# Two gathered rows per unit of the gate phases instead of one

## What was changed

In each unit of the gate phase VectorE makes two takes between its one-hot tile and its weighing where it made one, so 64 takes of a layer lie in the phase and not 32. The takes after it are renumbered (`to`), and the points counted in takes or chunks behind the phase move: the first weighing (`WEIGH_AT`, start and step in takes after the phase), the two gelus that ScalarE does for the gathered tiles (`GELU1_AT`, in chunks behind the phase, and the unit of the phase at which the first one is done).

```diff
-WEIGH_AT = ((50, 8), (32, 8))
+WEIGH_AT = ((46, 8), (30, 8))
...
-GELU1_AT = (26, 27)
+GELU1_AT = (22, 24)
@@ second_hot (ScalarE)
                 for u in range(UNITS_G):
-                    if u == SLOTS - G0_AT[L] + 1:
+                    if u == (SLOTS - G0_AT[L]) // 2 + 1:
                         gelus(L, 0)
@@ window_gates (VectorE)
                     if u < UNITS_G:
                         first_hot(L, u)
                     if u > 0:
-                        beside(u - 1)
+                        beside(2 * u - 2)
+                        beside(2 * u - 1)
                     if u < UNITS_G:
                         first_hot_gates(u)
                     if u > 0:
@@ experts (VectorE)
-                to = G0_AT[L] + UNITS_G
+                to = G0_AT[L] + 2 * UNITS_G
                 window_gates(L, lambda u: take(L, G0_AT[L] + u))
```

## What the kernel has to compute

```python
def block(args):                      # 128 tokens at a time
    xb, ib, gb = args
    ub = jnp.take(u, ib, axis=0)
    vb = jnp.take(v, ib, axis=0)
    act = jax.nn.gelu(jnp.einsum('td,ted->te', xb, ub))
    return jnp.einsum('te,ted->td', gb * act, vb)
```

## Where the time went without the edit

| | |
|---|---|
| median of 3 runs | 3507.13 us (3506.7 to 3512.7) |
| profiled execution, its own time | 3506.72 us |
| its span | 3504.9 us |
| PE busy | 2960.4 us, 84% |
| VectorE (DVE) busy | 2194.5 us, 63% |
| GpSimd (POOL) busy | 1274.5 us, 36% |
| ScalarE (ACT) busy | 563.0 us, 16% |
| VectorE multiply-adds, L1406, x512 | 648.4 us, 1284 ns each |
| VectorE dot products, L1396, x512 | 616.6 us, 1224 ns each |
| waits of the L1406 adds for their gathers | 230.1 us |
| DMA | 991.36 MB, mean 283 GB/s |

### Its profile

One profiled execution on the slowest core, in us unless ns is written; L12 is line 12 of the kernel. 1 busy time (PEld: TensorE's weight loads), 2 busy tenths in 40 slices (PEclk: granted clock), 3 DMA queues, 4 the chain that ended last, 5 costly groups with the idle time before them and its releaser, 6 DMA issues.

```text
span 3504.9 us, 33203 instructions
## 1 busy us (share of the span) xinstructions
PE 2960.4 (84%) x11580; PEld 2008.8 (57%) x11580; DVE 2194.5 (63%) x4190; ACT 563.0 (16%) x1341; POOL 1274.5 (36%) x1028
## 2 busy tenths in 40 slices
PE   8898889886697986899569988899956998888992
PEld 6447657765545654564255557578855465555641
DVE  0214889958965765355641325888699977664667
ACT  0101111116800000000022331111077000000000
POOL 0000311344364665345500000312644455565564
PEclk9999999998898998999889979999978999899996
DMA  8224568998699999889912105556976999999997
GB/s 327 72 74 166 210 231 301 371 394 295 184 401 360 411 403 379 309 344 410 411 37 72 36 25 198 216 201 240 413 255 211 338 387 406 406 365 365 384 409 295
DMA packets 261060, 991.36 MB, mean 283 GB/s; under 512 B 24752, under 2 KB 57904, under 8 KB 227376
## 3 DMA queue, kind: packets, MB, share of 16 engines
q0 software_dynamic: 147456, 536.94, 40.4%
q1 hardware_dynamic: 109856, 438.33, 33.0%
q10 hardware_dynamic: 3600, 14.18, 1.1%
HBM read 970.32 MB, written 19.04 MB: 282 GB/s over the span
## 4 chain that ended last, share of the span: by engine, by line
PE 46%; DMA 24%; DVE 15%; ACT 7%; POOL 4%; issue 3%; SPq 1%; DVEq 0%; ACTq 0%; POOLq 0%
PE psum L716 14%; PE psum L704 9%; DMA big<-in_v,idx 9%; PE psum L539 6%; DMA big<-in_u,idx 5%; PE psum L505 5%; DMA wring<-in_d 4%; POOL big L1680 4%; ACT rows L949 3%; PE psum L613 2%; DMA rows<-in_d 2%; DVE big L1396 2%; PE psum L743 2%; DMA wring<-in_wstream 2%; PE psum L586 2%
## 5 line engine op out<-in xcount | busy, mean ns | idle before, releaser
L1680 POOL DMA_INDIRECT big<-in_u,idx x512 | 640.3, 1251 | 1594.3 <-DVE idx L1317 780.1
L1680 POOL DMA_INDIRECT big<-in_v,idx x512 | 634.0, 1238 | 602.7 <-DVE hs L1406 472.7
L1406 DVE SCALAR_TENSOR_TENSOR hs<-big,dots,hs 128x1024 f32<-128x1024 f32 x512 | 648.4, 1284 | 231.3 <-DMA big<-in_v,idx 230.1
L1396 DVE CUSTOM_DVE_ANT_0 big<-big,hs 128x1024 f32<-128x1024 f32 x512 | 616.6, 1224 | 199.8 <-DMA big<-in_u,idx 193.7
L704 PE MATMUL psum<-hT,wring 128*128 128x256 f32 x2752 | 629.1, 389 | 93.1 <-DMA wring<-in_d 92.9
L704 PEld LDWEIGHTS psum<-hT,wring 128*128 128x128 f32 x2752 | 535.1, 195 | 199.0 <-issue 118.5
L716 PE MATMUL psum<-wring,big 128*128 128x512 f32 x1360 | 601.6, 598 | 23.0 <-DMA wring<-in_v 19.9
L716 PEld LDWEIGHTS psum<-wring,big 128*128 128x128 f32 x1360 | 260.7, 192 | 334.7 <-issue 309.2
L704 PE MATMUL psum<-hT,rows 128*128 128x256 f32 x1344 | 305.3, 386 | 47.6 <-DMA rows<-in_d 47.6
L922 ACT ACTIVATE big<-psum 128x512 f32<-128x512 f32 x128 | 76.4, 597 | 1614.5 <-PE psum L704 1614.5
L704 PEld LDWEIGHTS psum<-hT,rows 128*128 128x128 f32 x1344 | 259.5, 194 | 98.0 <-issue 60.4
(11 more groups left out here) (184 smaller groups left out, 2462.7 us busy)
## 6 DMA issues: line engine op xcount, KB each, us to landing
wring<-in_wstream SPq DMA_DIRECT2D x105, 1024.0 KB, 4.9
wring<-in_d SPq DMA_DIRECT2D x86, 1024.0 KB, 8.1
wring<-in_v SPq DMA_DIRECT2D x85, 1024.0 KB, 9.3
rows<-in_v SPq DMA_DIRECT2D x43, 1024.0 KB, 9.4
rows<-in_d SPq DMA_DIRECT2D x42, 1024.0 KB, 8.0
big<-spread SPq DMA_DIRECT2D x16, 1024.0 KB, 26.6
rows<-in_wstream SPq DMA_DIRECT2D x11, 1024.0 KB, 7.3
big<-in_wfirst SPq DMA_DIRECT2D x8, 1024.0 KB, 22.3
```

What stands on the lines that cost most here:

```text
L1396: dve.tensor_tensor_reduce(buf, buf, hs[:, t, :], 1.0, 0.0, ALU.mult, ALU.add, dots[:, t, s:s + 1]).then_inc(g_used, 1)
L1406: dve.scalar_tensor_tensor(total, ring[:, q % RING, :], dots[:, t, s:s + 1], total, ALU.mult, ALU.add).then_inc(g_used, 1)
L1680: pool.indirect_dma_start(ring[:, q % RING, :], None, table, bass.IndirectOffsetOnAxis(ap=idx[:, t, s:s + 1], axis=0)).then_inc(g_got[q % ...
```

## Timing with the edit

New time over old: 0.9947, so faster.

The changed kernel takes 3484.75 us (median of 10 runs, 3476.23 to 3494.51), the kernel before 3506.91 us (10 runs, 3499.43 to 3516.59). The ratio is 0.9947 with a 95% interval of 0.9936 to 0.9959: 22 us faster. The profiled execution has a span of 3474.4 us, near the low end of its runs, so differences between the two traces run a little higher than those between medians.

The account below looks back on a forecast made before the run. It took VectorE to set the pace in the gate phase and the DMA engines to bound the kernel outside it; 33 - 42 = -9 us per layer, -18 us in two, gave 3489 us, with 3470 to 3512 us for 8 times in 10.

Parts of the forecast that it names:

- The length of the phase: Gate phase, VectorE setting the pace: a second take makes units about 5.2 us, 33 us more in each layer.
- TensorE's end: End of the first layer: TensorE's table stream starts 33 us later and ends at 1748 us instead of about 1715 us.
- outside the phase is the DMA engines: Behind the gate phase: DMA engines bound the kernel, so 32 takes leaving, 1.30 us each, save 42 us per layer.
- The wait for the second gelu should stay about as long: Behind the phase: wait stays about 52.4 us; gelu moves four table chunks forward, dots end sooner by about as much.
- Both orders end together: End of the first layer: TensorE ends at 1748 us, the last adds at 1749 us, and no more is to be had.
- The sum: Whole kernel: 33 - 42 = -9 us per layer, -18 us in two, giving 3489 us.
- The rival of the prediction: TensorE's stream, started 33 us later, loses another 25 us per layer: about 3537 us; chance of slower 0.17.

## Looking back

### Why the prediction was right in its time and wrong in its mechanism

**The main cause.** The kernel gets faster because the multiply-adds of the second gathered tile start sooner, and they start when ScalarE, in its own order, comes to one gelu of 0.30 us. The change moves that gelu from behind chunk 26 to behind chunk 22 of TensorE's stream in the first layer (27 to 24 in the second layer). Counted from the start of the gate phase, the adds start at 647 us and not at 686 us, and end at 905 us and not at 935 us. With the takes moved and the gelu and weighings left where they were, the kernel took 3545.8 us, 42 us slower than before. With the gelu alone moved, by two chunks in the first layer and one in the second, and no take moved, it took 3478.8 us beside 3502.7 us of before, 24 us faster, which is as much as the whole change brought (22 us). With the weighings alone put back in the changed kernel it took 3487.5 us, so they play no part.

**What the moved takes do.** They let the dots end early enough for a gelu at chunk 22, and they delay TensorE's stream. The two nearly cancel. In the first layer the gelu alone brings 25 us, the full change 13 us, since TensorE then ends at 925.4 us and the adds at 905.0 us. In the second the gelu alone brings nothing, the full change 14.5 us (922.6 to 908.1 us). Without the moved takes the dots there end too late to move the gelu further than one chunk: in the kernel with one take per unit and both points moved, ScalarE already waited 2 us for the dots at that place.

**The length of the phase: right, by a sum that doesn't follow from its rows.** The prediction had 5.2 us per unit and 33 us more per layer. Measured were 5.24 us as a mean, and 32 and 31 us. But a take of 1.15 us in each of 32 units would be 37 us, and 32 units of 4.02 us are 129 us, not 134. A unit took 4.25 us as a mean before and grew by 0.99 us. In the kernel before VectorE didn't set the pace alone: in the units shown ScalarE's work of 4.0 us filled the unit as well, and VectorE waited 6.5 us in the phase for products that TensorE makes from ScalarE's tiles. In the changed kernel it does set the pace: in the same 140 us it waited 0.2 us for them, and ScalarE's wait for VectorE grew from 13.2 to 30.3 us. One more VectorE instruction per unit in place of the moved take cost 64 us in all.

**TensorE's end: right.** It was put at 1748 us and came at 1748.5 us. That its stream kept its length is the sum of two effects: the moved takes alone shorten it from 751.8 to 733.6 us in the first layer, and the gelu alone, which starts the adds sooner, lengthens it to 768.2 us. The prediction named neither.

**The step that failed: "outside the phase is the DMA engines", so 32 moved takes are worth 42 us.** Both halves missed. First the size: 42 us priced a gather at the full DMA rate, 1.30 us. In the stretch that the takes left, the chunks of the tables run beside them, and the kernel before issued 125 gathers in 265 us, one in 2.1 us. The dots of the second tile ended 37 us sooner although the phase was 32 us longer, which makes 69 us for 32 takes. Then the way to the end: sooner dots do nothing unless the gelu behind them comes sooner. With the gelu at its old chunk the wait for it doubled, from 52.4 to 105.7 us. A VectorE instruction in place of the moved takes, with the gelu at its old chunk, gives their worth at a fixed gelu: 3568.2 - 3545.8 = 22 us for 64 takes, at most 0.35 us each. Nor were the DMA engines the limit everywhere behind the phase: in the first layer of the changed kernel their share was 1.01 up to the wait and 1.02 behind it, but 0.58 in the 51 us that VectorE waited for the gelu. The order of one engine's instructions left them part idle there.

**"The wait for the second gelu should stay about as long": right as a number, misread.** It went from 52.4 to 51.0 us in the first layer and from 17.6 to 25.8 us in the second. By the prediction's own figures it should have changed: its dots would end 42 - 33 = 9 us sooner, and a gelu four chunks of 13.8 us ahead in a stream 33 us later would come 22 us sooner. That it stayed was luck: dots and gelu both came 37 to 39 us sooner. And the prediction took an unchanged wait for a wait that plays no part. It was the largest piece of free time on the path: from the gelu on, the adds took 249 to 259 us in the first layer in all seven variants with one or two takes and 252 us with three, so what moved the gelu moved the end of the adds.

**"Both orders end together": missed.** The adds were put at 1749 us and ended at 1728 us, so TensorE ends the first layer 20 us behind them. In the second layer they are 2 us apart.

**The sum.** -18 us were forecast, -22 us measured, 3489 us against 3484.75 us. That it came so near is partly luck, as two errors met: a relief taken too small (42 us for 69), and a path through the DMA engines in place of one that goes through the gelu and is cut off at TensorE's end.

**The rival of the prediction,** that TensorE's stream would lose 25 us per layer more to slow chunks, didn't come about: from its start to its end it took 751.8 us before and 752.9 us after in the first layer, 740.4 and 735.3 us in the second.

The Trainium skill says on its page "PSUM — Partial Sum Buffer", section "Engine vs sequencer instructions", that the queues of ScalarE, VectorE and GpSimdE are strict FIFO. The trace agrees: the gelu, whose dots had been done for 51 us, starts 0.49 us after the start of ScalarE's work on the chunk ahead of it (1470.10 and 1469.61 us in the changed kernel), and not in the 13 us gaps before.

### What to carry to other kernels

When one engine waits long for a very short instruction of an engine that is mostly idle, look at that instruction's place in its queue before moving any work: here one line (a gelu two chunks sooner in the first layer, one in the second) brought 24 us, and moving 64 takes without it cost 42 us. Read the DMA share of the wait by itself: it was 0.58, where the windows on either side showed 1.01 and 1.02. Work that is moved off a crowded stretch pays only if what consumes it also moves, and what it delays (here TensorE's stream, 32 us per layer) is the next bound, as three takes per unit showed with 3564.8 us, 80 us more than two. Price the moved piece by what it took in the stretch that it leaves (2.1 us), not by its share of the full rate (1.3 us).

### What the runs showed of the hardware that was not expected

In the first layer the second tile's adds are a stage of nearly fixed length. The 128 adds took 249 to 259 us in all eight kernels, 1.95 to 2.02 us each, while VectorE needs 1.28 us for one, and its 0.524 MB at the 406 GB/s that all transfers together had beside these adds would, as an estimate, take 1.3 us. TensorE's chunks come in beside them, at a DMA share of 1.02 in the changed kernel. In the second layer their length isn't fixed: 230 us with the gelu at its old place, in three kernels, and 245 to 249 us with the gelu moved, in five. When the gelu alone was moved this ate the whole of what the earlier start gave (15 us). TensorE's stream then ran beside the adds for 222 us, where it was 192 us before; that the longer overlap is the reason is a reading of these numbers, and no run separates it.

The Trainium skill, page "DMA: Bandwidth & Descriptors", section "Measured (HBM→SBUF, 128 partitions, SWDGE, issued from GpSimd)", has 425 GB/s for a transfer of 16 MB. The windows here, with gathers of 4 KB rows and chunks of 1 MB side by side, show 386 to 406 GB/s at a share of 0.99 to 1.02, a little below it.
